# Prompts' out projection, norm and FFN up phase interleaved with the latents' attention in layer 1 of a two-layer trunk

**Profile.** How to read it: one execution, slowest core, us unless ns; L and a number is a source line. 1 busy time by engine, 2 the same in 40 slices (tenths; PEclk the granted TensorE clock), 3 DMA queues, 4 the chain that set the end, 5 groups by cost and what they waited for, 6 DMA issues and landing times.

```text
span 1478.4 us, 24858 instructions; the slowest of 8 cores (1468.8 to 1478.4 us)
## 1 busy us (share of the span) xinstructions
PE 1278.7 (86%) x7509; PEld 622.5 (42%) x7509; DVE 701.3 (47%) x1253; ACT 801.0 (54%) x1320; POOL 67.4 (5%) x129
## 2 busy tenths in 40 slices
PE   1676678588999989979999999989699988999996
PEld 0323344232222333345555555545233355666542
DVE  0334656437223322258666631157755548566422
ACT  2445456456999989946333321164766637344211
POOL 1000010000000000010111000000000000110000
PEclk9985798778999999999999999989655598999998
DMA  9994330323100000074888543550000000994002
GB/s 185 190 185 81 85 59 1 100 86 58 37 1 1 1 1 1 1 123 78 148 144 141 94 81 70 96 101 1 1 1 1 1 1 13 165 166 72 1 25 89
DMA packets 27722, 99.37 MB, mean 67 GB/s; under 512 B 4624, under 2 KB 8112, under 8 KB 26064
## 3 DMA queue, kind: packets, MB, share of 16 engines
q0 software_dynamic: 19568, 74.76, 30.7%
q1 hardware_dynamic: 8032, 23.02, 5.1%
HBM read 165.37 MB, written 5.83 MB: 116 GB/s over the span
## 4 chain that ended last, share of the span: by engine, by line
PE 78%; DVE 8%; issue 6%; DMA 4%; ACT 3%; DVEq 0%; SPq 0%; ACTq 0%; POOL 0%; POOLq 0%
PE ps L1439 22%; PE ps L747 13%; PE ps L759 12%; PE ps L1519 12%; PE ps L931 4%; PE ps L1017 4%; PE ps L414 2%; DMA wm<-w_mod 2%; PE ps L558 2%; PE ps L1619 1%; DVE ot L822 1%; PE ps L1258 1%; PE ps L332 1%; DMA xTp<-xp 1%; PE ps L988 1%
## 5 line engine op out<-in xcount | busy, mean ns | idle before, releaser
L785 ACT ACTIVATE pt<-ps 128x772 bf16<-128x772 f32 (+7 forms) x496 | 354.0, 741 | 72.0 <-PE ps L759 62.5
L1439 PE MATMUL ps<-h2s,wup 128*128 128x387 bf16 (+3 forms) x1408 | 200.6, 299 | 1.6 <-DVE actT L1490 1.1
L1454 ACT ACTIVATE ct<-ps,consts 128x512 f32<-128x512 f32 (+2 forms) x132 | 88.4, 671 | 190.9 <-PE ps L1439 163.8
L1439 PE MATMUL ps<-h2p,wup 128*128 128x512 bf16 x704 | 164.6, 388 | 5.3 <-DMA wup<-w_up_r 2.2
L1439 PEld LDWEIGHTS ps<-h2s,wup 128*128 128x128 bf16 x1408 | 135.4, 97 | 61.3 <-issue 2.6
L1479 DVE SCALAR_TENSOR_TENSOR ct<-ps,consts,ct 128x510 f32<-128x510 f32 (+3 forms) x132 | 81.4, 616 | 103.2 <-ACT ct L1454 101.9
L818 DVE COPY rt<-ps 64x386 f32<-64x386 f32 (+1 forms) x24 | 14.5, 606 | 200.9 <-PE ps L747 200.8
L1439 PEld LDWEIGHTS ps<-h2p,wup 128*128 128x128 bf16 x704 | 69.1, 99 | 87.2 <-issue 14.4
L1519 PE MATMUL ps<-actT,wdn 128*128 128x386 bf16 (+1 forms) x528 | 99.3, 343 | 0.0
L407 ACT ACTIVATE sqr<-xTs 128x386 bf16<-128x386 f32 (+2 forms) x72 | 35.3, 511 | 104.0 <-DVE xTs L902 96.4
L1482 DVE SCALAR_TENSOR_TENSOR ct<-ps,consts,ct 128x510 f32<-128x510 f32 (+3 forms) x132 | 81.5, 617 | 14.5 <-DVE ct L1479 0.9
(11 more groups left out here) (214 smaller groups left out, 1673.5 us busy)
## 6 DMA issues: line engine op xcount, KB each, us to landing
wup<-w_up_r POOLq DMA_DIRECT2D x44, 512.0 KB, 7.4
wm<-w_mod POOLq DMA_DIRECT2D x24, 512.0 KB, 9.5
wmx<-w_mod POOLq DMA_DIRECT2D x24, 512.0 KB, 7.1
wdn<-w_down_r POOLq DMA_DIRECT2D x8, 704.0 KB, 8.2
wdx<-w_down_r POOLq DMA_DIRECT2D x8, 704.0 KB, 17.7
woute<-w_out_e POOLq DMA_DIRECT2D x2, 2048.0 KB, 29.7
xc<-xc SPq DMA_DIRECT2D x2, 2048.0 KB, 8.2
xTs<-xc SPq DMA_DIRECT2D x2, 1544.0 KB, 49.6
```

The lines of the kernel that those rows point to most:

```text
L785: A.activation(pt[t % 6][:nk, :, a:b], ps[:nk, h.b:h.b + 2, a:b], AF.Exp, scale=un["scale"]).then_inc(h.empty, 1)
L1439: ins = T.matmul(banks[h.b][:, 0:c1 - c0], wup[q % 4][:, kc, w0:w0 + 128], U["h"][:, kc, c0:c1], start=(kc == 0), stop=(kc == 7))
L1454: A.activation(ct[i % 4][:, 0:v1 - v0], banks[hg.b][:, s_:s_ + v1 - v0], AF.Identity, bias=cb[:, jj:jj + 1], scale=cw[:, jj, 1:2]).then_in ...
```

**Timings so far.**

| | us |
|---|---|
| time before, median of 3 | 1480.68 (1479.73 to 1482.47) |
| profiled execution | 1479.49 |
| span of its slowest core | 1478.4 (other cores from 1468.8) |
| TensorE busy | 1278.7 (86%) |
| ScalarE busy | 801.0 (54%) |
| VectorE busy | 701.3 (47%) |
| GpSimd busy | 67.4 (5%) |

**Reference program.**

```python
D_MODEL, BATCH, SEQ, DEC_BATCH, DEC_SEQ, PAST_LEN = 1024, 16, 256, 2, 2048, 512
WINDOW, HEAD_DIM, N_HEADS_C, N_KV_C, D_FF, CONV_W = 128, 64, 16, 2, 2816, 3
...
def window_attention_with_context(q, k, v, k_ctx, v_ctx, scale, sink):   # latents: blocks of 128 queries
    ...
        ok = (jnp.abs(rel) <= WINDOW) & (kpos >= 0) & (kpos < S)
        bias = jnp.concatenate([jnp.where(ok, 0.0, NEG_INF).astype(jnp.float32), ctx_bias], axis=-1)
        return softmax_attend(qq, jnp.concatenate([kb, k_ctx], axis=1),
                              jnp.concatenate([vb, v_ctx], axis=1), scale, bias=bias, sink=sink)

def odd_mixer(h, w_in, sink, w_out, rope, ctx):
    ...
    if ctx is None:      # prompts
        o = dense_attention_blocked(q, k, v, HEAD_DIM ** -0.5, sink=sk)
    else:                # latents
        o = window_attention_with_context(q, k, v, ctx[0], ctx[1], HEAD_DIM ** -0.5, sk)
    return o.reshape(B, T, -1) @ w_out, (k, v)

def conv_ffn(h, w_up, conv_w, conv_b, w_down):
    gate, val = jnp.split(h @ w_up, 2, axis=-1)
    gp = jnp.pad(gate, ((0, 0), (1, 1), (0, 0)))
    gate = gp[:, :-2] * conv_w[0] + gp[:, 1:-1] * conv_w[1] + gp[:, 2:] * conv_w[2] + conv_b
    return (jax.nn.silu(gate) * val) @ w_down

def trunk(x, cond, W, rope_e, rope_o, cache):
    for l in range(DEPTH):       # layer 0: even_mixer, layer 1: odd_mixer
        sh1, sc1, g1, sh2, sc2, g2 = modulation(cond, W['w_mod'][l], W['b_mod'][l])
        h = rmsnorm(x, W['g_mix_norm'][l]) * (1 + sc1) + sh1
        ...
        x = x + g1 * o
        h = rmsnorm(x, W['g_ffn_norm'][l]) * (1 + sc2) + sh2
        x = x + g2 * conv_ffn(h, W['w_up'][l], W['conv_w'][l], W['conv_b'][l], W['w_down'][l])
    return rmsnorm(x, W['g_final']), states
```

**Change tried.**

- The prompts' and the latents' attention of layer 1 are two calls now. The latents' call takes three functions (`fill`), which TensorE, ScalarE and VectorE/GpSimd call once per key tile. They put the prompts' out projection (key tiles 7 to 30), norm (to tile 43) and FFN up phase (from tile 45, two w_up tiles for each unit of nine key tiles) between the attention's instructions.
- To make room in PSUM, the latents' units share one pair of accumulator banks (4 and 5) instead of alternating between two pairs; gate and value of the prompts' FFN have one bank each (6 and 7).
- In the latents' attention the reciprocal of the sums is one VectorE instruction instead of Ln and Exp on ScalarE, and the final scaling runs on GpSimd.
- For the prompts silu is ScalarE's Tanh of half the gate, then a multiply and an add on GpSimd, and the factor 0.5 in VectorE's last multiply.
- All 22 tiles of w_up are loaded twice: for the prompts during the attention, and for the latents in the up phase, which has the latents' columns alone. Of w_down two tiles are loaded ahead of the attention, and the others from w_up tile 13 of the latents' up phase on.
- The activations lie in two tensors, `actP` and `actS`. Out projection after the attention covers the latents alone.

Left out of the diff below: the split of `norm_apply` into a part for each engine, new semaphores, the argument `act` at the calls of layer 0, and the part of `ffn_down` that takes the activations from the chunk.

```diff
--- before.py
+++ after.py
...
@@ -701,16 +708,18 @@
-        def pair_attention(units, recip_act, mods=(), lag=2):
+        def pair_attention(units, recip_act, mods=(), lag=2, fill=None):
             pt = [mem.alloc("pt%d" % i, [2, units[0]["w"]], BF16) for i in range(6)]
-            ot = [mem.alloc("ot%d" % i, [512], F32) for i in range(2)]
-            rt = [mem.alloc("rt%d" % i, [512], F32) for i in range(2)]
+            ot = [mem.alloc("ot%d" % i, [units[0]["w"]], F32) for i in range(2)]
+            rt = [mem.alloc("rt%d" % i, [units[0]["w"]], F32) for i in range(2)]
             base_pv, base_fin, base_rl = hp_pv.n, hp_fin.n, hp_rl.n
             tiles, slot, masked, nmask = [], 0, {}, hp_msk.n
             for u, un in enumerate(units):
                 un["t0"] = len(tiles)
                 un["modt"] = min(4, len(un["tiles"]) - 1)
-                un["acc"] = [hold(4 + 2 * (u % 2) + half, readers=2, told=False) for half in range(2)]
+                un["acc"] = [hold((4 if un.get("one") else 4 + 2 * (u % 2)) + half, readers=2, told=False) for half in range(2)]
                 for ti in range(len(un["tiles"])):
                     if un["tiles"][ti][4] is not None:
                         nmask += 1
@@ -758,6 +767,8 @@
                     for (half, k_, q_, c0, c1) in parts:
                         ins = T.matmul(banks[h.b + half][:nk, c0:c1], k_, q_, start=True, stop=True)
                     ins.then_inc(h.full, 1)
+                    if fill is not None:
+                        fill[0](t)
                     if t >= lag:
                         pv(t - lag)
                     if ti == un["modt"]:
@@ -787,6 +798,8 @@
                         fin(pend.pop(0)[0])
                     if ti == len(un["tiles"]) - 1:
                         pend.append((u, t + lag + 2))
+                    if fill is not None:
+                        fill[1](t)
                 for u, t in pend:
                     if recip_act:
                         fin(u)
@@ -795,20 +808,31 @@
                 def scale_out(u):
                     un = units[u]
                     w = un["w"]
-                    V.wait_ge(hp_rl.sem, base_rl + u + 1)
-                    V.tensor_tensor(un["out"], ot[u % 2][:, 0:w], rt[u % 2][:, 0:w], ALU.mult).then_inc(hp_fin.sem, hp_fin.one())
+                    e = G if un.get("pool") else V
+                    e.wait_ge(hp_rl.sem, base_rl + u + 1)
+                    e.tensor_tensor(un["out"], ot[u % 2][:, 0:w], rt[u % 2][:, 0:w], ALU.mult).then_inc(hp_fin.sem, hp_fin.one())
+                def recip(u):
+                    r_ = rt[u % 2]
+                    w = units[u]["w"]
+                    V.reciprocal(r_[:, 0:w], r_[:, 0:w]).then_inc(hp_rl.sem, hp_rl.one())
+                    scale_out(u)
                 for u, un in enumerate(units):
                     w = un["w"]
                     for k, hm in un.get("modh", ()):
                         mod_dve(k, hm)
                     for ti, (nk, parts, a, b, mask) in enumerate(un["tiles"]):
+                        t = un["t0"] + ti
+                        if fill is not None and u >= 1 and ti == 3:
+                            recip(u - 1)
                         if mask is not None:
-                            t = un["t0"] + ti
                             h = tiles[t][2]
                             V.wait_ge(h.empty, h.done)
                             V.tensor_tensor(pt[t % 6][:nk, :, a:b], pt[t % 6][:nk, :, a:b],
                                             mask.unsqueeze(1).broadcast_to([nk, 2, b - a]), ALU.mult).then_inc(hp_msk.sem, hp_msk.one())
+                        if fill is not None:
+                            fill[2](t)
                     V.wait_ge(hp_pv.sem, base_pv + un["t0"] + len(un["tiles"]))
                     if u >= 2:
                         V.wait_ge(hp_fin.sem, base_fin + u - 1)
@@ -830,11 +854,12 @@
                     if recip_act:
                         if u >= 1:
                             scale_out(u - 1)
-                    else:
-                        V.reciprocal(r_[:, 0:w], r_[:, 0:w]).then_inc(hp_rl.sem, hp_rl.one())
-                        scale_out(u)
+                    elif fill is None:
+                        recip(u)
                 if recip_act:
                     scale_out(len(units) - 1)
+                elif fill is not None:
+                    recip(len(units) - 1)
             at_tensor()
             at_scalar()
...
         h2s = mem.alloc("h2s", [8, TS], BF16)
         def up_load(q):
-            l, jj = q // NJ, q % NJ
+            l, jj = min(q // NJ, 1), q % NJ
             G.dma_start(out=wup[q % 4][:], in_=d_wup[l, jj]).then_inc(ld_up[q % 4].sem, ld_up[q % 4].dma())
         def dn_load(q):
@@ -1394,7 +1419,7 @@
-        def ffn_up(l, units, first, mods_at={}, resident=None):
+        def ffn_up(l, units, first, actT, q0, mods_at={}, resident=()):
             cw = cst("convw%d" % l).rearrange("p (j k) -> p j k", k=3)
@@ -1420,16 +1445,17 @@
                 for i, what, k in sorted(todo):
                     if what == 0:
                         G.wait_ge(work[i][1].full, work[i][1].at)
-                        up_load(l * NJ + k)
-                        if resident is not None and 6 <= k < 14:
-                            G.dma_start(out=resident[k - 6][:], in_=d_wdn[l, k - 6]).then_inc(ld_dx[k - 6].sem, ld_dx[k - 6].dma())
+                        up_load(q0 + k)
+                        for m, at in resident:
+                            if at == k:
+                                dx_load(m)
                     else:
                         mod_load(k)
             def up_tensor():
                 seen = set()
                 for i, (jj, u) in enumerate(seq):
-                    U, (hg, hv), q = units[u], work[i], l * NJ + jj
+                    U, (hg, hv), q = units[u], work[i], q0 + jj
                     T.wait_ge(ld_up[q % 4].sem, 16 * (q // 4 + 1))
                     for h, (c0, c1), w0 in ((hg, U["g"], 0), (hv, U["v"], 128)):
                         room(h)
...
@@ -1734,6 +1760,9 @@
                              lambda m, half, a, b: KcP[64 * half:64 * half + 64, a:b],
                              lambda m, t, half: VcP[:, t, 64 * half:64 * half + 128], SC_C, lambda m: OTp[:, m, :],
                              lambda m: [(pq[m].empty, pq[m].done), (c_k.sem, 1), (c_v.sem, 1)], lambda m: (m, m + 8))
+        pair_attention(units, True)
+        mem.free("QcP", "KcP", "VcP")
+        units = []
         for m in range(8):
...
-                units.append(dict(scale=SC_C, w=b - a, tiles=tl, pv=pvs, out=OTs[:, m, a:b], sink=(m, m + 8),
+                units.append(dict(scale=SC_C, w=b - a, tiles=tl, pv=pvs, out=OTs[:, m, a:b], sink=(m, m + 8), one=True, pool=True,
...
         V.wait_ge(ld_band.sem, 16)
         V.wait_ge(rp_done.sem, rp_done.n)
-        pair_attention(units, True)
-        mem.free("QcP", "KcP", "VcP", "QcS", "KcS", "VcS", "KcX", "VcX", "band")
+        mem.free("wdn0", "wdn1", "rsp")
+        th = [mem.alloc("th%d" % i, [512], F32) for i in range(2)]
         h2p = mem.alloc("h2p1", [8, TP], BF16)
+        actP = mem.alloc("actP", [NJ, TP], BF16)
+        resident = [mem.alloc("wdx%d" % m, [NJ, 128], BF16) for m in range(2)]
+        cw1, cb1 = cst("convw1").rearrange("p (j k) -> p j k", k=3), cst("convb1")
+        p_fin = hp_fin.n
+        hop = [hold(6) for m in range(8)]
+        NP2 = Norm(lambda c: xTp[:, c, :], TP, bank=7)
+        NP2.add_parts(range(8))
+        p_base = ff_act.n
+        hgv = [(hold(6, by=ff_c2, at=p_base + j + 1), hold(7, by=ff_act, at=p_base + j + 1)) for j in range(NJ)]
+        p_acted = p_base + NJ
+        OP0, FF0 = 7, 45
+        def dx_load(m):
+            G.dma_start(out=resident[m][:], in_=d_wdn[1, m]).then_inc(ld_dx[m].sem, ld_dx[m].dma())
+        def op_pe(m, part):
+            h = hop[m]
+            if part == 0:
+                room(h)
+                if m == 0:
+                    T.wait_ge(ld_wouto.sem, ld_wouto.n)
+                    T.wait_ge(hp_fin.sem, p_fin)
+            for kc in range(4 * part, 4 * part + 4):
+                ins = T.matmul(banks[h.b], wouto[:, kc, m * 128:(m + 1) * 128], OTp[:, kc, :], start=(kc == 0), stop=(kc == 7))
+            if part == 1:
+                ins.then_inc(h.full, 1)
+        def op_dve(m):
+            h = hop[m]
+            V.wait_ge(h.full, h.at)
+            V.scalar_tensor_tensor(xTp[:, m, :], banks[h.b], mod_gate(1, 0, m, 0), xTp[:, m, :], ALU.mult, ALU.add).then_inc(h.empty, 1)
+        def op_act(m):
+            A.wait_ge(hop[m].empty, hop[m].done)
+            square_part(NP2, m)
+        def up_pe(j, what, part):
+            q, h = NJ + j, hgv[j][what]
+            if part == 0:
+                T.wait_ge(ld_up[q % 4].sem, 16 * (q // 4 + 1))
+                room(h)
+            for kc in range(4 * part, 4 * part + 4):
+                if j == 0 and what == 0:
```

(151 more changed lines are left out.)

**Forecast.** TensorE was taken as the bound from the latents' attention to the last down projection. Attention 89 us more, drain 2 us more, the part behind 78 us less: net +13 us, 1494 us, range 1455 to 1550.

**After the run.** Slower: a run takes 4.0% more time than it did.

| | before | after |
|---|---|---|
| time, median | 1480.68 us (1479.73 to 1482.47) | 1539.95 us (1539.52 to 1540.38) |
| ratio after / before | | 1.0398, 95% interval 1.0386 to 1.0411 |
| span of the slowest core | 1478.4 us | 1538.2 us |

The change makes the kernel 59 us slower. The direction was forecast, the size was not: 13 us were expected, and the time lies inside the stated range of 1455 to 1550 us, but the slowdown is four and a half times the one forecast. Some executions on this chip fall into a second, slower state; all medians and ratios here are of the others.

What follows compares the result with a forecast made beforehand.

Steps and rivals of the forecast that it cites:

- 195 us for the filled attention: Latents' attention with the prompts' work in it: 195 us for 106, 89 us more.
- 2 for the joint ahead of it: Between the prompts' and the latents' attention: 2 us for the drain.
- one PSUM bank each for gate and value: Filled units: TensorE waits for bias step, conv tap and multiply, 0.78 + 0.75 + 0.68 us, before the second value.
- The 11 units with FFN tiles: Filled attention: 11 of 16 units carry two FFN tiles, 13.3 us a unit, 146 us.
- 3.1 us of attention and 7.1 us of FFN: TensorE's work in each unit with two FFN tiles, at full clock.
- The first five units, with out projection and norm: Start of the filled attention: these units take some 49 us.
- 106 us of before: Latents' attention before the change: 106 us at a granted clock of 0.50, TensorE 95% busy.
- Part of it at a lowered clock: Filled units: part of their 146 us runs at a lowered clock, with no separate size given.
- The part behind the attention: From the latents' attention's end to the last down projection: 125 us in place of 203, 78 us gone.
- The norm that nothing covers any more: Behind the attention: idle wait of about 12 us for the latents' norm, covered before by the prompts' FFN tiles.
- DMA was forecast to stretch the up phase: Latents' up phase: loading 12.3 MB at 165 GB/s makes it about 90 us instead of 76.

**Why the prediction was wrong.**

**The main cause of the measured outcome.** The changed kernel is 59 us slower because the latents' attention with the prompts' work in it takes 261 us where the attention alone took 134, while the part behind it shrinks only from 201 to 129 us. In each of the 11 filled units TensorE stands still for 3.2 us until the one value bank is handed over, and some of its matmuls then run at 1.2 GHz. With GpSimd's two silu steps left out and VectorE's multiply moved ahead of the next tile's tap, this wait vanished, the mean granted clock of the filled units rose from 0.88 to 0.99, and the kernel took 1486.1 us: 54 of the 59 us were gone. On one core the filled units became 52.6 us shorter, 34.6 by the wait and 18.1 by TensorE's own busy time.

That run also freed VectorE from running beside GpSimd, which had slowed two of its masks up to three times (146 columns: 658 ns in the mean, and 211 ns without). This explains at most a part: with the two GpSimd steps alone left out the masks are as fast, and the kernel gained 24 us, not 54; and with the attention's scaling moved from GpSimd to VectorE the same masks were slower still, 1079 ns, and yet the kernel was 12 us faster. How much of the 24 us is due to the masks was not separated.

**The step that failed: 195 us for the filled attention and 2 for the joint ahead of it, measured 261.** The mechanism was named: the forecast said that one PSUM bank each for gate and value makes TensorE wait for bias step, tap and multiply before the second value, and the wait is there, released by that multiply, in all 11 units. Its size was wrong, and so were the other terms of the sum.
- The 11 units with FFN tiles were put at 13.3 us each, 146 us; they take 17.4, 190.9 us, and 199.4 us with the drain at the end. The forecast took 3.1 us of attention and 7.1 us of FFN as TensorE's work, counted from columns alone, which left 3.1 us for waits and low clock together. Measured are 13.3 us of TensorE's busy time and 4.05 us of idle time in the mean of a unit (in one of them waits of 3.22, 0.55 and 0.30). With the wait removed, busy time is still 11.7 us: so 1.5 us a unit is work that the count of columns missed, 1.6 us is the low clock, and some 1 us is waits beyond the 3.1.
- The wait is longer than forecast because the chain was followed through ScalarE and VectorE and not through GpSimd, whose part was put at nothing. GpSimd's queue holds the attention's scaling, which waits for a 1.75 us reciprocal, ahead of two silu steps of 1.3 to 1.4 us. VectorE's multiply started 1.07 us late because of them. With those two steps alone left out the wait was 2.1 us and the kernel took 1516.2 us.
- The first five units, with out projection and norm, were put at 49 us and the joint between the two attentions at 2 us; together they take 61.6. One wait of 7.4 us lies at the joint: TensorE needs the first exponentials of the latents, and in ScalarE's queue the prompts' last two reciprocals stand ahead of them, which wait 2.6 us each for VectorE to drain the accumulators.

**The direction was right by a misread row.** The forecast set the filled attention against 106 us of before, the window from 1075 to 1181 us. The latents' attention begins at 1050.7 on that core and lasts until 1184.7, 134 us, so the window began in its middle. With the right 134 us (and 201 in place of 203 behind it) the forecast's own terms would have given 13 us faster. That it said slower was luck: the slip of 28 us hid a part of the too small 195. The 46 us between the 13 forecast and the 59 measured are 64 for the attention, 4 for the part behind it, 2 for its time before and 4 ahead of the attention, less these 28.

**The clock was weighed rightly, and not as a term.** "Part of it at a lowered clock" stood in the forecast without a price. The filled units run at 0.88; behind the long wait four matmuls take 1.89 us instead of 1.04. The runs order the two: with the two GpSimd steps left out the wait is 2.1 us and the clock at 0.93; with the multiply moved as well the wait is gone and the clock at 0.99. The Trainium skill, page TensorE: Matmul & The Clock Gate, section "A second HAM failure mode: psum-queue depth-cycling", says that small idle gaps of TensorE while it cycles through PSUM banks let the clock go back and forth between its two levels. This trace agrees as far as the clock does go back and forth around waits for a PSUM bank; but the small gaps did not do it here, for with gaps of 0.3 and 0.6 us left in each unit and the long wait gone the clock stayed at 0.99.

**The part behind the attention was right: 125 us forecast, 129 measured.** The norm that nothing covers any more costs 11.1 us (forecast 12). DMA was forecast to stretch the up phase by 14 us, and TensorE waits 14.2 us for w_up there. With four w_down tiles loaded before the phase, this fell to 2.2 us and the kernel took 1524.5 us.

**Why the change would not have won even with the hand-off for free.** In the old attention TensorE was 89% busy, at a clock of 0.50, so work put between its tiles finds little idle time; what it can bring is the higher clock for the attention's own matmuls. The run with the hand-off removed has this gain, and loses it again. From the latents' attention to the down phase on core 5 TensorE is busy 278.2 us in it where the kernel before has 312.6, 34 us less, and idle 57 us where the kernel before has 22, 35 us more. The largest waits in it are 12.8 us for w_up, 11.1 for the latents' norm, 9.9 for exponentials (7.4 at the joint) and 8.8 at the accumulators. Of them only the one for w_up was tried by itself, in the changed kernel. An order of the chain that hides the hand-off with GpSimd's silu kept was not tried, nor the single repairs together.

**The interleaving itself helps.** With the same work in the same form called behind the attention, the kernel took 1598.8 us, 59 more: the attention alone took 156 us with one accumulator pair, and each pair of w_up tiles 12.2 us for 7.1 us of matmuls. What costs is the form that the work had to take to fit between the tiles: one bank where there were eight to rotate through, one accumulator pair where there were two, Tanh and two GpSimd steps where there was one Silu. How much of the 12.2 us is due to the single bank and how much to the longer silu was not separated.

**What to carry to other kernels.**

Before work is put between the tiles of another stage, count what it may gain: here TensorE was already busy, and the gain was only the clock. Then follow each buffer that the merge leaves single through every engine's queue to the instruction that frees it, with whatever stands ahead of it in that queue; here a scaling that waited for a reciprocal and a multiply placed behind another tile's tap held TensorE more than three microseconds per unit. And find a stage's start in the trace by its first instruction, before its duration is used in a sum.

**What the runs showed of the hardware.**

- VectorE's mask of 146 columns took 658 ns in the mean in the filled units and 211 ns in the run without GpSimd's silu steps; that of 220 columns 632 and 244 ns; that of 514 columns, which runs when GpSimd has no silu step, 419 and 420 ns. Core 5, the changed kernel first and then the run without the steps:

```profile
L832 DVE TENSOR_TENSOR pt<-pt,band 110x146 bf16<-110x146 bf16 x12 | 7.9, 658 | 11.0 <-ACT pt L796 11.0
L832 DVE TENSOR_TENSOR pt<-pt,band 110x220 bf16<-110x220 bf16 x10 | 6.3, 632 | 8.2 <-ACT pt L796 8.2
```

```profile
L832 DVE TENSOR_TENSOR pt<-pt,band 110x146 bf16<-110x146 bf16 x12 | 2.5, 211 | 5.8 <-ACT pt L796 5.8
L832 DVE TENSOR_TENSOR pt<-pt,band 110x220 bf16<-110x220 bf16 x10 | 2.4, 244 | 4.1 <-ACT pt L796 4.1
```

The Trainium skill, page SBUF — State Buffer, section "Who interferes with whom", says that a VectorE instruction with two SBUF inputs and a GpSimd instruction that reads SBUF exclude each other for a whole instruction; by that rule, this trace agrees: a mask of 220 columns that began inside a GpSimd silu step ended 0.14 us after it, 1.15 us in all, and one that overlapped no GpSimd instruction took 0.21 us.

```profile
1204.41 1.26 POOL L1870 TENSOR_TENSOR th<-th,ct 128x512 f32<-128x512 f32 x1
...
1204.66 1.15 DVE L832 TENSOR_TENSOR pt<-pt,band 110x220 bf16<-110x220 bf16 x1 [1.82 <-ACT pt L796]
```

- ScalarE loaded a table once for Tanh in the filled units, 1.3 us, and Exp and Tanh then alternated without another load: no cost of the change lies there.
